# A hybrid decoder step on one core: the norms' sums of squares as two rounded matmuls, one weight unit later, and the low parts of the token differences issued one at a time

## The chip, the cores and the metric

The kernel runs on one core of one Trainium2 chip. The metric is the device time of one execution in microseconds (us); a smaller number is better.

## The reference

One inference step through two decoder layers, for 512 new tokens of one sequence and 4 new tokens of each of 8 running sequences (544 tokens in all, 1024 features). Each layer has a SwiGLU feed-forward network (FFN) with a half-step residual, a token mixer (gated linear attention in layer 0, HGRN2 in layer 1), a second FFN, and a gated embedding of a per-layer input. Ahead of each of these eight, and once at the end, stands an RMS norm:

```python
def rms_norm(x, w):
    xf = x.astype(jnp.float32)
    y = xf * lax.rsqrt(jnp.mean(xf * xf, axis=-1, keepdims=True) + RMS_EPS)
    return (y * w.astype(jnp.float32)).astype(x.dtype)

def swiglu(h, w_gu, w_down):
    gate, up = jnp.split(h @ w_gu, 2, axis=-1)
    return (jax.nn.silu(gate) * up) @ w_down
...
    for li in range(DEPTH):
        h = h + 0.5 * swiglu(rms_norm(h, ffn1_norm[li]), ffn1_w_gu[li], ffn1_w_down[li])
        u = rms_norm(h, mix_norm[li])
        ...
        h = h + m
        h = h + 0.5 * swiglu(rms_norm(h, ffn2_norm[li]), ffn2_w_gu[li], ffn2_w_down[li])
        gate = jax.nn.sigmoid(rms_norm(h, ple_norm[li]) @ ple_w_gate[li])
        h = h + gate * (p[li] @ ple_w_proj[li])
```

## The kernel before

All operands are float32, kept with features on the partitions and the 544 tokens along the free axis, in two halves of 272. A product of two float32 operands is made from three products of rounded operands (type fp32r): each operand is split in a high part (rounded by ScalarE) and a low part (the rest, subtracted by VectorE), and TensorE adds high x high, low x high and high x low in PSUM. Weights come in units of 128x1024 through a ring of four slots: SyncE loads a unit, ScalarE makes its high part (`high`, L1111), VectorE its low part (`low`, L1655), and TensorE uses it in `products` (L564): 8 feature tiles x 3 parts x 2 halves, 48 matmuls of 128x272. `low` runs up to two units ahead (`ahead`).

A norm's gain is multiplied into the token features ahead of the matmul, its reciprocal root is multiplied in when the result leaves PSUM, so TensorE can start a stage before the norm is done. The squares are made by ScalarE (in `t_gate` and `t_up` by turns), added up over the eight feature tiles by POOL in `ssq` (L2321), and summed over the partitions by TensorE with a matrix of ones: the function `norm(e)` of TensorE's block (L590), two float32 matmuls of 128x272, which the profile shows as four instructions; `by_token` adds five small ones (L594) for the mixers' values. ScalarE's `norm(e)` loads the activation table (L1146), then makes `rstd` by a logarithm (L1150) and an exponential (L1155). Norm `e` counts 0 to 7: FFN, mixer, FFN, embedding gate, and the same for layer 1. TensorE calls `norm` after the first unit of a stage; in the first FFN after the third, and there the sums come from tokens in `t_gate`. The next unit that would overwrite the norm's PSUM banks (pair 4 and 5; 2 and 3 in the first FFN) waits for `rstd_done`.

An FFN (`ffn(F)`, F = 0 to 3) makes its first two pairs of gate and up units plainly (`chunk(0)`, `chunk(1)`, four units). For the other 20 pairs it uses a scheme of seven block products (L635, 12 matmuls each) on halves of the features and tokens, with sums of weight blocks (`w_sums`: S3 and S1 in `sums` L1724, S2 in `sum2` L1734, S4 in `sum4` L1742) and differences of token blocks (`u_diffs`: T1, T2, T3, T4, made in float32 by VectorE in `diffs`, L1691 to L1701, high parts by ScalarE L1257, low parts by VectorE in `diffs_low`, L1709). TensorE's order for pair k is: product 0; for k > 0 the last product (5) of pair k-1; product 4 (T2); 1; 2 (T3); 3 (T1); 6 (T4). Product 4 waits for ScalarE's copy of product 0 within PSUM, product 3 for a second such copy (`part_copy`, L1210). The low parts of a pair's weights are made in five steps (`low_part(k, 0)` to `(k, 4)`, L1751: the unit itself, S2, S3 and S1, a corner, S4), their high parts by ScalarE (S4's at L1202).

Each engine runs its own instruction list in order, with waits on semaphores; the order is written by hand. What matters around the change:

- VectorE at an FFN's start: two `low`, `diffs`, then for F > 0 `gate_out(0)` (L1682, needs `rstd`), `diffs_low`, `sums(0)`, `sum2(0)`, `low_part(0, 0)`; for F = 0 `sums(0)`, `sum2(0)`, `diffs_low`, `gate_out(0)`, `low_part(0, 0)`. Then `low_part(0, 1)`, `gate_out(1)`, `low_part(0, 2)`, `low_part(0, 3)`, `sum4(0)`, `low_part(0, 4)`, `sums(1)`, `sum2(1)`, `low_part(1, 0)`, and so on.
- ScalarE at an FFN's start for F > 0: two `high`, four quarter copies, `norm(e)`, the four high parts of the differences, `high_rows(0)`, `up_out(0)`, `silu(0)` and then the high parts of the sums, copies and `silu(1)`; `high_sum4(0)` stands ahead of the second `part_copy`.
- POOL multiplies gate and up (L2334) once `silu` is through.
- `t_gate` and `t_up` hold squares, then gate and up; POOL clears part of `t_up` in the mixers once the squares are added.

Of the kernel before, what the change touches and what calls it, by code (L numbers as in the profile page):

```python
# [18 lines left out]
ALU = mybir.AluOpType  # L19
# [133 lines left out]
def _build(nc, a, o, ctx):  # L153
# [13 lines left out]
    ones = sb("ones", [P, P])  # L167
# [9 lines left out]
    ssq = sb("ssq", [P, T])  # L177
    tG = sb("t_gate", [P, T])
# [71 lines left out]
    def gain_row(e):  # L250
# [9 lines left out]
        "out_state dve_const pool_const ident_made x_turned h_done uh_done sq_done u_done ssq_added norm_mm "  # L260
# [147 lines left out]
    def norm_bank(e):  # L408
        return 4 if e else 2
# [138 lines left out]
    def _(pe):  # L548
# [33 lines left out]
        def norm(e, by_token=False):  # L582

            pe.wait_ge(s["ssq_added"], 8 * e + 8)
            pe.wait_ge(s["h_done"], 8 * e + 7)
            if e == 0:
                pe.wait_ge(s["up_evicted"], 1)
            sums = ssq if e else tG
            for hf in range(2):
                mm = pe.matmul(ps[:, norm_bank(e) + hf, 0:HALF], ones[:, :], sums[:, hf * HALF:(hf + 1) * HALF], start=True, stop=True)  # L590
            if by_token:
                for c in range(5):
                    t0 = c * P if c < 4 else LASTTILE
                    mm = pe.matmul(ps[:, 4, 300 + c:301 + c], ssq[:, t0:t0 + P], ones[:, 0:1], start=True, stop=True)  # L594
            mm.then_inc(s["norm_mm"], 1)

        def ffn(F):
# [3 lines left out]
            def chunk(f):  # L601
                bank = 4 * f
                if f == 0 and e == 0:
                    pe.wait_ge(s["h_done"], 5)
                elif f == 0:
                    pe.wait_ge(s["h_done"], 8 * e + 6)
                else:
                    pe.wait_ge(s["h_done"], 8 * e + 8)
                    if e:
                        pe.wait_ge(s["rstd_done"], e + 1)  # L610
                for up in range(2):
                    n = base + 2 * f + up
                    unit_ready(n)
                    products(n % RING, KT_D, 0, KT_D, bank + 2 * up, UH, UL,
                             before=wait_u(e) if f == 0 else None).then_inc(s["mm_units"], 1)
                    if up == 0 and f == (0 if e else 1):
                        norm(e)
                    if e == 0 and f == 0 and up == 0:
                        vectors()
                    if e == 0 and f == 1 and up == 0:  # L620
                        pe.wait_ge(s["vec_made"], 2)
# [26 lines left out]
            for k in range(NK):  # L648
# [10 lines left out]
                if k == 0:  # L659
                    pe.wait_ge(s["diff_lo"], 4 * F + 4)  # L660
# [4 lines left out]
                pe.wait_ge(s["sum_lo"], nth(F, 5, k, 3))  # L665
                product(2, *diff(T3), b + 3, True)
                pe.wait_ge(s["part_copied"], nth(F, 3, k, 2))
                product(3, *diff(T1), b + 1, False)
                pe.wait_ge(s["sum_lo"], nth(F, 5, k, 4))
                product(6, *diff(T4), b + 2, False)  # L670
# [21 lines left out]
        def feature_tile(gr, j, n):  # L692
# [4 lines left out]
            elif gr.g == 0 and j == 2:  # L697
                pe.wait_ge(s["h_done"], 8 * e + 8)
                pe.wait_ge(s["rstd_done"], e + 1)
                pe.wait_ge(s["feat_out"], gr.feat0 + j - 1)  # L700
# [15 lines left out]
            elif 2 <= j < gr.nfeat:  # L716
                pe.wait_ge(s["feat_out"], gr.feat0 + j - 1)
# [8 lines left out]
            if j == 0 and gr.g == 0:  # L726
# [266 lines left out]
        def ple(l):  # L993
            n = START["ple", l]
            e = 4 * l + 3
            for i, m in enumerate(PLE_ORDER):
# [10 lines left out]
                if m == 0:  # L1007
                    norm(e)

# [7 lines left out]
                    mm.then_inc(s["p_turned"], 1)  # L1017
                if m is None:
# [18 lines left out]
        pe.wait_ge(s["dve_const"], 1)  # L1037
# [62 lines left out]
    def _(act):  # L1100
# [43 lines left out]
        def norm(e, by_token=False):  # L1144

            act.preload_act_table_set("natural_log_exp_and_others")  # L1146
            act.wait_ge(s["norm_mm"], e + 1)
            if by_token:
                act.activation(rstdT[:, :], ps[:, 4, 300:305], ACT.Ln, bias=consts[:, 0:1], scale=1.0 / D).then_inc(s["ln_done"], 1)
# [500 lines left out]
    def _(dve):  # L1650
# [10 lines left out]

        def tile_low(e, m):
# [9 lines left out]
        def ffn(F):  # L1672
# [11 lines left out]
            def diffs():  # L1684
# [4 lines left out]
                for i in range(KH):  # L1689
                    dve.wait_ge(s["b11_made"], 4 * F + i + 1)  # L1690
                    dve.scalar_tensor_tensor(out=td(T1, i), in0=H[:, i, t2], scalar=gains[:, gain_row(e), i:i + 1],  # L1691
                                             in1=SUM[:, i, 0:HALF], op0=ALU.mult, op1=ALU.subtract).then_inc(s["diff_u"], 1)
                for i in range(KH):
# [10 lines left out]
            def diffs_low():  # L1704

                dve.wait_ge(s["diff_u"], 16 * F + 16)
                for i, (t, sign) in enumerate(((T1, -1.0), (T2, -1.0), (T3, 1.0), (T4, -1.0))):
                    dve.wait_ge(s["diff_hi"], 4 * F + i + 1)
                    dve.scalar_tensor_tensor(out=TD[:, t, 1, :], in0=TDF[:, t, 1, :], scalar=sign,  # L1709
                                             in1=TD[:, t, 0, :].bitcast(F32), op0=ALU.mult, op1=ALU.subtract)\  # L1710
                       .then_inc(s["diff_lo"], 1)
# [81 lines left out]
            if e:  # L1793
                gate_out(0)
                diffs_low()
# [3 lines left out]
            else:  # L1799
                sums(0)  # L1800
                sum2(0)
                diffs_low()
                gate_out(0)
                low_part(0, 0)
            low_part(0, 1)
            gate_out(1)
            for k in range(NK):
                if k:
                    out21(k - 1)
                low_part(k, 2)  # L1810
                low_part(k, 3)
                sum4(k)
                if k:
# [72 lines left out]
        def features(gr):  # L1886
# [10 lines left out]
            for j, (dst, h, scale) in enumerate(dests):  # L1897
# [11 lines left out]
                ahead(n)  # L1909
                if gr.gi == 1 and j == 1:  # L1910
# [287 lines left out]
        def ple(l):  # L2198
# [9 lines left out]
            for i, m in enumerate(PLE_ORDER):  # L2208
# [3 lines left out]
                if m == 0:  # L2212
                    dve.wait_ge(s["p_turned"], l + 1)
# [37 lines left out]
        dve.memset(ones[:, :], 1.0).then_inc(s["dve_const"], 1)  # L2251
# [61 lines left out]
    def _(pool):  # L2313
# [23 lines left out]
        def mix(gr):  # L2337
# [7 lines left out]
            if gr.g == 0:  # L2345
                pool.wait_ge(s["ssq_added"], 8 * gr.norm + 8)
# [97 lines left out]
```

## Time and profile before

| | |
|---|---|
| median of three runs | 2256.8 us (2255.14 to 2256.95) |
| the profiled execution: its time, its span | 2256.46 us, 2254.7 us |
| TensorE matmuls busy, weight loads busy | 2238.1 us (99%), 2188.1 us (97%) |
| VectorE, ScalarE, POOL busy | 1577.7, 1093.8, 395.6 us |
| granted TensorE clock, mean | 0.996 of full speed |

PE is TensorE, PEld its weight loads, DVE VectorE, ACT ScalarE, POOL GpSimd, SP SyncE. The span is from the first to the last instruction of the profiled execution; 1.8 us of its time lie outside it. The chain of waits follows the work that ended last back from the last instruction. Times in rows are us from the span's start; a start in a timeline can lie a little before the end of the instruction ahead, since an engine's instructions overlap at their edges.

### The profile page before, as it was taken

To read this page: it belongs to the slowest core of one execution; us is meant where nothing else is said; L and a number is where in the kernel's file an instruction comes from. 1 tells how busy PE (TensorE), PEld (TensorE's weight loads), DVE (VectorE), ACT (ScalarE), POOL (GpSimd) and SP (SyncE) were. 2 spreads that over 40 slices of the span, in tenths; PEclk is the share of its full clock that TensorE was granted. 3 is DMA by queue.
4 is the path that set the end of the run, shared out by engine and by line. 5 is a ranking of instruction groups with operands and counts; after the bars stand their busy time and mean duration, and the time that the engine had idled before them with its cause. 6 is when DMAs were issued, how large, how long until landed. Compare 5 with 4: busy or idle time off the path is not lost.

```text
span 2254.7 us, 41882 instructions
## 1 busy us (share of the span) xinstructions
PE 2238.1 (99%) x17570; PEld 2188.1 (97%) x17570; DVE 1577.7 (70%) x2136; ACT 1093.8 (49%) x1581; POOL 395.6 (18%) x271
## 2 busy tenths in 40 slices
PE   9999999999999999999999999999999999999998
PEld 9999999988899999999999999998999999999998
DVE  7888833657578888535788884359678688886344
ACT  7555523353545555423655562265465565555234
POOL 3222101112111221000222210005022212220001
PEclk9999999999999999999999999999999999999998
DMA  4333422324242333333233333322332333333231
GB/s 135 111 96 95 117 82 83 92 68 127 66 136 75 104 104 101 94 97 91 63 111 94 107 97 98 93 76 57 97 114 76 99 94 94 108 99 108 81 103 41
DMA packets 387338, 213.36 MB, mean 95 GB/s; under 512 B 7007, under 2 KB 381438, under 8 KB 387150
## 3 DMA queue, kind: packets, MB, share of 16 engines
q1 hardware_dynamic: 386928, 210.59, 32.9%
q8 instruction: 139, 2.28, 0.4%
q14 instruction: 49, 0.40, 0.1%
q10 hardware_dynamic: 190, 0.05, 0.0%
q0 software_dynamic: 32, 0.03, 0.0%
HBM read 198.98 MB, written 11.67 MB: 93 GB/s over the span
## 4 chain that ended last, share of the span: by engine, by line
PE 95%; ACT 2%; DVE 2%; issue 1%; DMA 0%; SPq 0%; POOL 0%; ACTq 0%; DVEq 0%
PE ps L564 46%; PE ps L635 37%; PE ps L769 5%; PE ps L807 2%; PE ps L867 1%; PE ps L927 1%; PE ps L942 1%; PE ps L898 1%; PE ps L848 1%; PE ps L783 0%; DMA w_raw<-in_ffn_w_gu_dram 0%; DVE w_low L1751 0%; PE ps L914 0%; PE ps L881 0%; PE ps L590 0%
## 5 line engine op out<-in xcount | busy, mean ns | idle before, releaser
L635 PE MATMUL ps<-u_diffs,w_high 128*128 128x272 f32 x2560 | 487.3, 287 | 2.2 <-DVE w_low L1751 1.7
L635 PEld LDWEIGHTS ps<-u_diffs,w_high 128*128 128x128 f32 x2560 | 401.6, 188 | 3.1 <-issue 3.0
L635 PE MATMUL ps<-u_diffs,w_low 128*128 128x272 f32 x1280 | 368.8, 288 | 0.0
L1655 DVE TENSOR_TENSOR w_low<-w_raw,w_high 128x1024 fp32r<-128x1024 f32 x205 | 262.8, 1299 | 92.3 <-ACT w_high L1111 92.0
L2334 POOL TENSOR_TENSOR hidden<-t_gate,t_up 128x544 f32<-128x544 f32 x84 | 191.5, 2280 | 714.9 <-ACT t_gate L1233 714.9
L564 PE MATMUL ps<-hid_high,w_high 128*128 128x272 f32 x1408 | 290.5, 287 | 0.0
L564 PE MATMUL ps<-hid_high,w_low 128*128 128x272 f32 x1408 | 289.5, 288 | 0.0
L564 PE MATMUL ps<-hid_low,w_high 128*128 128x272 f32 x1408 | 289.2, 287 | 0.0
L635 PE MATMUL ps<-u_high,w_low 128*128 128x272 f32 x960 | 278.3, 290 | 0.0
L635 PE MATMUL ps<-u_low,w_high 128*128 128x272 f32 x960 | 275.8, 287 | 0.0
L635 PE MATMUL ps<-u_high,w_high 128*128 128x272 f32 x960 | 275.3, 287 | 0.3 <-DVE w_low L1751 0.3
L1111 ACT ACTIVATE w_high<-w_raw 128x1024 fp32r<-128x1024 f32 x205 | 210.7, 1051 | 106.6 <-PE ps L564 77.3
L564 PE MATMUL ps<-u_high,w_high 128*128 128x272 f32 (+2 forms) x1168 | 245.2, 291 | 2.2 <-DVE u_low L1668 1.7
L564 PE MATMUL ps<-u_high,w_low 128*128 128x272 f32 (+2 forms) x1168 | 241.6, 288 | 0.0
L564 PE MATMUL ps<-u_low,w_high 128*128 128x272 f32 (+2 forms) x1168 | 240.4, 287 | 0.0
L635 PEld LDWEIGHTS ps<-u_diffs,w_low 128*128 128x128 f32 x1280 | 240.4, 188 | 0.0
L1751 DVE TENSOR_TENSOR w_low<-w_sums,w_high 128x512 fp32r<-128x512 f32 (+1 forms) x240 | 208.8, 870 | 21.7 <-ACT w_high L1202 20.6
L1136 ACT ACTIVATE u_high<-h_resid,vectors 128x544 fp32r<-128x544 f32 x48 | 36.1, 752 | 379.3 <-DVE h_resid L1851 322.5
L564 PEld LDWEIGHTS ps<-hid_low,w_high 128*128 128x128 f32 x1408 | 220.1, 188 | 0.0
L564 PEld LDWEIGHTS ps<-hid_high,w_low 128*128 128x128 f32 x1408 | 219.3, 189 | 0.0
L564 PEld LDWEIGHTS ps<-hid_high,w_high 128*128 128x128 f32 x1408 | 219.2, 188 | 0.0
L564 PEld LDWEIGHTS ps<-u_high,w_high 128*128 128x128 f32 x1168 | 184.5, 188 | 5.6 <-DVE u_low L1668 2.3
(280 smaller groups left out, 4218.9 us busy)
## 6 DMA issues: line engine op xcount, KB each, us to landing
w_raw<-in_ffn_w_gu_dram SPq DMA_DIRECT2D x176, 512.0 KB, 5.1
w_raw<-in_ffn_w_down_dram SPq DMA_DIRECT2D x64, 512.0 KB, 3.9
w_raw<-in_hgrn_w_in_dram SPq DMA_DIRECT2D x32, 512.0 KB, 4.1
w_raw<-in_gla_w_in_dram SPq DMA_DIRECT2D x25, 512.0 KB, 4.0
w_raw<-in_ffn_w_down_dram SPq DMA_DIRECT2D x32, 384.0 KB, 4.3
w_raw<-in_ple_w_gate_dram SPq DMA_DIRECT2D x16, 512.0 KB, 4.8
states_s<-in_state_gla_dram SPq DMA_DIRECT2D x8, 512.0 KB, 5.0
out_gla_s_dram<-states_s SPq DMA_DIRECT2D x8, 512.0 KB, 4.0
```

Source lines behind the costliest of these rows:

```text
L564: mm = pe.matmul(ps[:, bank + hf, 0:t1 - t0], weights(slot, w0 + k, wk, m0, P, kw), x[:, kk - w0, t0:t1], start=(kk == 0 and part == 0), s ...
L635: mm = pe.matmul(ps[:, bank, 0:HALF], half_slot(w, base, h)[:, k * P:(k + 1) * P], x(k), start=start and k == 0 and part == 0, stop=k == K ...
L769: mm = pe.matmul(ps[:, V_BANKS[c], :], x[:, kk, t0:t0 + P], w[:, n % RING, k * 512:(k + 1) * 512], start=(kk == 0 and part == 0), stop=(kk ...
L807: mm = pe.matmul(ps[:, b0 + x // 4, (x % 4) * P:(x % 4 + 1) * P], KTb[:, l % 2, x * P:(x + 1) * P], QTb[:, l % 2, x * P:(x + 1) * P], star ...
L848: mm = pe.matmul(ps[:, c % 2, h * gr.V:(h + 1) * gr.V], KD[:, h * NCH + c, :], V[:, c, h * gr.V:(h + 1) * gr.V], start=True, stop=True)
L867: pe.matmul(ps[:, 4 + j, c * P:(c + 1) * P], V[:, c, j * P:(j + 1) * P], AT[:, h * NCH + c, :], start=(c == 0), stop=False, skip_group_che ...
L898: mm = pe.matmul(ps[:, 4 + j, c * P:(c + 1) * P], ST[:, c - 1, j * P:(j + 1) * P], chunk_of(Q, h * NCH + c), start=False, stop=(c == NCH - ...
L1111: act.activation(WH[:, slot, :], RAW[:, slot, :], ACT.Copy).then_inc(s["hi_made"], 1)
L1136: act.activation(flat_of(UH, m), flat_of(H, m), ACT.Copy, scale=gain_of(e, m)).then_inc(s["uh_done"], 1)
L1655: dve.tensor_tensor(WL[:, slot, :], RAW[:, slot, :], WH[:, slot, :].bitcast(F32), ALU.subtract)\
L1751: dve.tensor_tensor(half_slot(WL, base, h, n), src, half_slot(WH, base, h, n).bitcast(F32), ALU.subtract)\
L2334: pool.tensor_tensor(HID[:, f, :], tG[:, :], tU[:, :], ALU.mult).then_inc(s["hid_mul"], 1)
```

## The change

`norm` sums the squares of norms 1 to 7 with matmuls on rounded operands. ScalarE copies `ssq` rounded into a high part, VectorE subtracts it for a low part (`ssq_low`), and TensorE runs the ones matrix, now of type fp32r, over both, four matmuls of 128x272 into the same two banks. The parts lie where `t_gate` and `t_up` lie. Norm 0 keeps its float32 matmuls, and `by_token` its five. TensorE's `norm` comes after the second unit of a stage instead of the first (norm 0 stays); in the embedding gates after the transposes of the token input. Its PSUM banks become 6 and 7 for norms 2, 4, 5 and 6, so the unit that waits for `rstd_done` is one later as well. `diffs_low` is cut in single steps, T2, T3, T1, T4, spread over VectorE's list, and TensorE waits for each ahead of the product that uses it. POOL's clearing of `t_up` waits for the norm's matmuls.

```diff
-    ones = sb("ones", [P, P])
+    with ExitStack() as region:
+        ones_set = sb("ones_set", [P, P], F32, region)
+    ONES = sb("ones", [P, P], F32R)
+    ones = ONES[:, :].bitcast(F32)
...
     ssq = sb("ssq", [P, T])
+    with ExitStack() as region:
+        SSQ_PARTS = [sb(nm, [P, T], F32R, region) for nm in ("ssq_high", "ssq_low")]
...
     def norm_bank(e):
-        return 4 if e else 2
+        return (2, 4, 6, 4, 6, 6, 6, 4)[e]
...
             pe.wait_ge(s["ssq_added"], 8 * e + 8)
-            pe.wait_ge(s["h_done"], 8 * e + 7)
             if e == 0:
+                pe.wait_ge(s["h_done"], 7)
                 pe.wait_ge(s["up_evicted"], 1)
-            sums = ssq if e else tG
-            for hf in range(2):
-                mm = pe.matmul(ps[:, norm_bank(e) + hf, 0:HALF], ones[:, :], sums[:, hf * HALF:(hf + 1) * HALF], start=True, stop=True)
+                for hf in range(2):
+                    mm = pe.matmul(ps[:, norm_bank(e) + hf, 0:HALF], ones[:, :], tG[:, hf * HALF:(hf + 1) * HALF], start=True, stop=True)
+            else:
+                pe.wait_ge(s["h_done"], 8 * e + 8)
+                pe.wait_ge(s["ssq_lo"], e)
+                for i, x in enumerate(SSQ_PARTS):
+                    for hf in range(2):
+                        mm = pe.matmul(ps[:, norm_bank(e) + hf, 0:HALF], ONES[:, :], x[:, hf * HALF:(hf + 1) * HALF],
+                                       start=(i == 0), stop=(i == 1))
...
                     pe.wait_ge(s["h_done"], 8 * e + 8)
-                    if e:
-                        pe.wait_ge(s["rstd_done"], e + 1)
                 for up in range(2):
                     n = base + 2 * f + up
+                    if f and up and e:
+                        pe.wait_ge(s["rstd_done"], e + 1)
...
-                    if up == 0 and f == (0 if e else 1):
+                    if (f, up) == ((0, 1) if e else (1, 0)):
                         norm(e)
...
                 if k == 0:
-                    pe.wait_ge(s["diff_lo"], 4 * F + 4)
+                    pe.wait_ge(s["diff_lo"], 4 * F + 1)
...
                 pe.wait_ge(s["sum_lo"], nth(F, 5, k, 3))
+                if k == 0:
+                    pe.wait_ge(s["diff_lo"], 4 * F + 2)
                 product(2, *diff(T3), b + 3, True)
                 pe.wait_ge(s["part_copied"], nth(F, 3, k, 2))
+                if k == 0:
+                    pe.wait_ge(s["diff_lo"], 4 * F + 3)
                 product(3, *diff(T1), b + 1, False)
                 pe.wait_ge(s["sum_lo"], nth(F, 5, k, 4))
+                if k == 0:
+                    pe.wait_ge(s["diff_lo"], 4 * F + 4)
                 product(6, *diff(T4), b + 2, False)
...
             elif gr.g == 0 and j == 2:
                 pe.wait_ge(s["h_done"], 8 * e + 8)
-                pe.wait_ge(s["rstd_done"], e + 1)
-                pe.wait_ge(s["feat_out"], gr.feat0 + j - 1)
...
             elif 2 <= j < gr.nfeat:
+                if j == 3:
+                    pe.wait_ge(s["rstd_done"], e + 1)
                 pe.wait_ge(s["feat_out"], gr.feat0 + j - 1)
...
-            if j == 0 and gr.g == 0:
+            if j == 1 and gr.g == 0:
                 norm(e, True)
...
                 if m == 0:
-                    norm(e)
...
                     mm.then_inc(s["p_turned"], 1)
+                    norm(e)
...
             act.preload_act_table_set("natural_log_exp_and_others")
+            if e:
+                act.wait_ge(s["ssq_added"], 8 * e + 8)
+                act.activation(SSQ_PARTS[0][:, :], ssq[:, :], ACT.Copy).then_inc(s["ssq_hi"], 1)
             act.wait_ge(s["norm_mm"], e + 1)
...
+        def ssq_low(e):
+
+            dve.wait_ge(s["ssq_hi"], e)
+            dve.tensor_tensor(SSQ_PARTS[1][:, :], ssq[:, :], SSQ_PARTS[0][:, :].bitcast(F32), ALU.subtract).then_inc(s["ssq_lo"], 1)
...
                                              in1=SUM[:, i, 0:HALF], op0=ALU.mult, op1=ALU.subtract).then_inc(s["diff_u"], 1)
+                if e:
+                    ssq_low(e)
...
             diffs()
             if e:
                 gate_out(0)
-                diffs_low()
+                diff_low(1, T2, -1.0)
                 sums(0)
                 sum2(0)
                 low_part(0, 0)
             else:
                 sums(0)
                 sum2(0)
-                diffs_low()
+                diff_low(1, T2, -1.0)
                 gate_out(0)
                 low_part(0, 0)
             low_part(0, 1)
+            diff_low(2, T3, 1.0)
             gate_out(1)
             for k in range(NK):
                 if k:
                     out21(k - 1)
                 low_part(k, 2)
+                if k == 0:
+                    diff_low(0, T1, -1.0)
                 low_part(k, 3)
                 sum4(k)
+                if k == 0:
+                    diff_low(3, T4, -1.0)
...
+                if gr.g == 0 and j == 0:
+                    ssq_low(gr.norm)
...
                 if m == 0:
+                    ssq_low(e)
                     dve.wait_ge(s["p_turned"], l + 1)
...
-        dve.memset(ones[:, :], 1.0).then_inc(s["dve_const"], 1)
+        dve.memset(ones_set[:, :], 1.0).then_inc(s["dve_const"], 1)
+        dve.wait_ge(s["dve_const"], 1)
+        dve.tensor_copy(ONES[:, :], ones_set[:, :]).then_inc(s["dve_const"], 1)
...
             if gr.g == 0:
-                pool.wait_ge(s["ssq_added"], 8 * gr.norm + 8)
+                pool.wait_ge(s["norm_mm"], gr.norm + 1)
```

`diff_low(i, t, sign)` is the body of the old loop in `diffs_low` for one T.

## Rows read from the trace of the kernel before

**Rows 1.** The page's chain that ended last, by engine.
```profile
PE 95%; ACT 2%; DVE 2%; issue 1%; DMA 0%; SPq 0%; POOL 0%; ACTq 0%; DVEq 0%
```
**Rows 2.** The same chain in order of time (start, us, what): norms, a unit.
```profile
391.69 0.92 PE ps L590 x4
...
462.47 6.02 PE ps L564 x48
...
1037.99 0.92 PE ps L590 x4
...
1102.81 1.18 PE ps L590 x4
```
**Rows 3.** The same chain in the first FFN, from the second gate eviction.
```profile
43.66 0.71 DVE t_gate L1682
44.37 2.91 DVE w_low L1751 x2
47.28 0.61 DVE w_sums L1742
...
47.98 0.64 ACT w_high L1202
...
48.64 0.06 DVE w_low L1751
...
51.11 1.23 DVE w_low L1751
...
52.48 7.63 PE ps L635 x59
```
**Rows 4.** TensorE's timeline, second FFN, product 4 of pair 0.
```profile
691.26 0.49 PE L635 MATMUL ps<-u_diffs,w_high 128*128 128x272 f32 x2 [0.56 <-DVE w_low L1751]
```
**Rows 5.** VectorE's timeline, second FFN (start, us, line, operation, count).
```profile
677.89 6.08 DVE L1709 SCALAR_TENSOR_TENSOR u_diffs<-u_diffs_full,u_diffs 128x1088 fp32r<-128x1088 f32 x4
...
689.28 0.72 DVE L1682 TENSOR_TENSOR t_gate<-ps,rstd 128x544 f32<-128x544 f32 x1 [1.71 <-issue]
...
691.05 0.69 DVE L1751 TENSOR_TENSOR w_low<-w_raw,w_high 128x512 fp32r<-128x512 f32 x1
691.65 0.69 DVE L1742 TENSOR_TENSOR w_sums<-w_sums,w_raw 128x512 f32<-128x512 f32 x1
693.10 1.17 DVE L1751 TENSOR_TENSOR w_low<-w_sums,w_high 128x512 fp32r<-128x512 f32 x1 [0.76 <-ACT w_high L1202]
...
696.05 1.22 DVE L1751 TENSOR_TENSOR w_low<-w_raw,w_high 128x1024 fp32r<-128x1024 f32 x1
```
**Rows 6.** ScalarE's timeline, first FFN, the exponential of norm 0.
```profile
38.06 0.66 ACT L1155 ACTIVATE rstd<-rstd 128x544 f32<-128x544 f32 x1
```
**Rows 7.** VectorE: durations by line (ns min/median/max); a group (busy us, mean ns).
```profile
L1709 DVE SCALAR_TENSOR_TENSOR u_diffs<-u_diffs_full,u_diffs x16: 1281/1286/2479, 34.4 to 1822.2; 128x1088 fp32r<-128x1088 f32 x16
...
L2234 DVE TENSOR_TENSOR p_low<-p_feat,p_high 128x544 fp32r<-128x544 f32 x4 | 2.7, 719 | 0.0
```
**Rows 8.** The token input of the embedding gates: issues and landing times.
```profile
L529 SPq DMA_DIRECT2D p_tok<-in_p_sample_dram x2: 499/502/504, 1033.9 to 2174.7; - x2
...
DMA to landing us min/median/max: 3.8/3.9/4.0
```
**Rows 9.** TensorE's timelines, third FFN: second unit's first weight load; product 0.
```profile
1103.89 0.30 PEld L564 LDWEIGHTS ps<-u_high,w_high 128*128 128x128 f32 x2 [0.33 <-DVE w_low L1655]
...
1122.13 0.36 PE L635 MATMUL ps<-u_high,w_high 128*128 128x272 f32 x1
```
**Rows 10.** VectorE's timeline, first FFN.
```profile
34.45 4.89 DVE L1709 SCALAR_TENSOR_TENSOR u_diffs<-u_diffs_full,u_diffs 128x1088 fp32r<-128x1088 f32 x4
...
45.42 1.86 DVE L1751 TENSOR_TENSOR w_low<-w_raw,w_high 128x512 fp32r<-128x512 f32 x1
```
**Rows 11.** TensorE's timeline, first FFN, product 3 of pair 0.
```profile
48.95 0.52 PE L635 MATMUL ps<-u_diffs,w_high 128*128 128x272 f32 x2
```
**Rows 12.** POOL's timeline, first FFN, the second product of gate and up.
```profile
45.36 1.36 POOL L2334 TENSOR_TENSOR hidden<-t_gate,t_up 128x544 f32<-128x544 f32 x1 [2.18 <-ACT t_gate L1233]
```

More of the change, by code:

```diff
@@ L259, in _build @@
         "raw0 raw1 raw2 raw3 hi_made lo_made mm_units pc masks_made tail_zero const_dma norm_in x_in x_in0 x_in1 x_in2 x_in3 w_gkup_in p_in s0_in out_y "
-        "out_state dve_const pool_const ident_made x_turned h_done uh_done sq_done u_done ssq_added norm_mm "
+        "out_state dve_const pool_const ident_made x_turned h_done uh_done sq_done u_done ssq_added ssq_hi ssq_lo norm_mm "
         "b11_made diff_u diff_hi diff_lo sums_made sum_hi sum_lo prod_mm part_copied prod_out down_scaled "
@@ L593, in norm @@
                     t0 = c * P if c < 4 else LASTTILE
-                    mm = pe.matmul(ps[:, 4, 300 + c:301 + c], ssq[:, t0:t0 + P], ones[:, 0:1], start=True, stop=True)
+                    mm = pe.matmul(ps[:, norm_bank(e), 300 + c:301 + c], ssq[:, t0:t0 + P], ones[:, 0:1], start=True, stop=True)
             mm.then_inc(s["norm_mm"], 1)
@@ L1035, in turn @@
                                 src[0:T_SAMPLE, 4, m * P:(m + 1) * P], ident[0:T_SAMPLE, 0:T_SAMPLE])
-        pe.wait_ge(s["dve_const"], 1)
+        pe.wait_ge(s["dve_const"], 2)
         for i in range(20):
@@ L1146, in norm @@
             act.preload_act_table_set("natural_log_exp_and_others")
+            if e:
+                act.wait_ge(s["ssq_added"], 8 * e + 8)
+                act.activation(SSQ_PARTS[0][:, :], ssq[:, :], ACT.Copy).then_inc(s["ssq_hi"], 1)
             act.wait_ge(s["norm_mm"], e + 1)
             if by_token:
-                act.activation(rstdT[:, :], ps[:, 4, 300:305], ACT.Ln, bias=consts[:, 0:1], scale=1.0 / D).then_inc(s["ln_done"], 1)
+                act.activation(rstdT[:, :], ps[:, norm_bank(e), 300:305], ACT.Ln, bias=consts[:, 0:1], scale=1.0 / D).then_inc(s["ln_done"], 1)
             act.activation(halves(rstd[:, :]), pair(norm_bank(e)), ACT.Ln, bias=consts[:, 0:1], scale=1.0 / D).then_inc(s["ln_done"], 1)
@@ L1702, in diffs, with diff_low @@
                                              in1=td(T2, i), op0=ALU.mult, op1=ALU.subtract).then_inc(s["diff_u"], 1)
-            def diffs_low():
+            def diff_low(i, t, sign):
                 dve.wait_ge(s["diff_u"], 16 * F + 16)
[L1707 to L1711, printed above, removed]
+                dve.wait_ge(s["diff_hi"], 4 * F + i + 1)
+                dve.scalar_tensor_tensor(out=TD[:, t, 1, :], in0=TDF[:, t, 1, :], scalar=sign,
+                                         in1=TD[:, t, 0, :].bitcast(F32), op0=ALU.mult, op1=ALU.subtract)\
+                   .then_inc(s["diff_lo"], 1)
             def sums(k):
```

## The prediction, made before the changed kernel was run

> **What bounds the kernel now.** I read the chain of waits by engine first: TensorE holds 95% of it [rows 1], so a change counts only where it shortens TensorE's own stream or moves a wait that TensorE meets. Then the same chain in order of time [rows 2], for the pieces that the change touches. A unit of 48 matmuls on rounded operands takes 6.02 us, 0.125 each; the four matmul instructions of a norm's sum on f32 take 0.92, 0.23 each. Last the four FFN starts, where ScalarE and VectorE feed TensorE with little in hand. In the first FFN the chain is not TensorE's but VectorE's from 43.66 to 52.48 [rows 3]: gate eviction, two lows, sum S4, over ScalarE's high part of S4 to its low, the next pair's sums and low, and only then product 0 of pair 1. Whatever is put into that stretch of VectorE moves TensorE one for one. In the later FFNs TensorE waits at the same product start for ScalarE's copy of product 0 (0.56 us before product 4, which the profile puts down to a low that is not even asked for there [rows 4]); the lows of the token differences had ended at 677.89 + 6.08 = 683.97, some 7 us before [rows 5]. So waiting for one low at a time removes no wait that exists.
>
> **The change, part by part.** The sum is made against the profiled execution, 2256.5 us (its span 2254.7 and 1.8 around it), 0.3 under the median of 2256.8.
>
> 1. **Two rounded matmuls for one f32.** Four instructions stay four, at 4 x 0.125 = 0.50 for 0.92 [rows 2]: -0.42 for each of seven norms. The matmul with the low part repeats shape and type of the high one, so I price them alike. For both mixers and both embedding gates I take the whole: -1.68.
>
> 2. **ScalarE's rounding of the sums and VectorE's difference.** One activation of 128x544, 0.66 [rows 6], and one two-input operation, 0.72 [rows 7], per norm. ScalarE would otherwise only wait for the norm there; VectorE does its difference between the first and second set of token differences. Cover: the whole unit of 6.02 by which the norm is now later. Cost 0; without the cover 1.4 per norm. Behind the norm ScalarE's high parts of the differences, the first silu and VectorE's first gate slip by 6.02 - 0.42 = 5.6, but two units, 12 us, still lie between the norm and product 0: 0 of a possible 1 for each of three FFNs. The ones are copied once at the start, while TensorE waits for its input: 0.
>
> 3. **One unit later, in the mixers.** The norm's result is asked for by the fourth unit instead of the third, so one unit lies between, as before. That unit must now also cover VectorE's second feature eviction (0.7 us, as one of that size takes [rows 7]) and one low. I take 0 of a possible 1 each. POOL's clearing of the key tile waits for the norm too; it is used after all features, so 0.
>
> 4. **In the embedding gates** the token transposes come before the norm and start 0.92 earlier. Their tile's last transfer is issued at 1033.9 and lands 3.8 to 4.0 later [rows 8], at 1037.7 to 1037.9; the unit ahead ends at 1037.99 [rows 2]. So 0, at worst some tenths.
>
> 5. **One unit later, in the third FFN.** There the old norm filled a wait: the next unit's first weight load stood idle until the low of its weights, and began at 1103.89 [rows 9]; the sum had ended by then. Moved behind that unit, the norm's 0.50 is no longer hidden. Three units on, product 0 comes at 1103.89 + 3 x 6.02 + 0.50 = 1122.45 instead of 1122.13 [rows 9]: +0.3, not -0.42.
>
> 6. **The lows of T3, T1 and T4 in the first FFN.** The four took 34.45 to 39.34 [rows 10], and VectorE's next step needed the reciprocal roots, made by ScalarE only at 38.06 + 0.66 [rows 6]. That shadow hid them; now it holds T2's alone. One is (4.89 - 0.08)/4 = 1.20. T3's goes ahead of the gate at 43.66, T1's and T4's between the lows and sums behind it, all in the chain of rows 3. Only the pause between S4's sum and its low (47.89 to 48.64 [rows 3], 0.75) takes some back: 3 x 1.20 - 0.75 = 2.85, taken as **+2.8** on product 0 of pair 1 at 52.48. A second way agrees: the two lows ahead of S4, T3's and T1's, delay ScalarE's second partial copy, and product 3 at 48.95 [rows 11], by 2.4; that is the lower bound.
>
> 7. **The same lows in FFNs two to four.** The gate eviction that opens the stretch is tied to TensorE and starts at 689.28 less 0.42. From there the next pair's low ended 696.05 + 1.22 - 689.28 = 7.99 later [rows 5]. Add T1's and T4's lows (2.40), take off the pause that T4's fills (0.75): 9.64, so 698.5. POOL's product of gate and up falls into this stretch. Before, part of that was pause; it stretched one low by 1.17 - 0.69 = 0.5 [rows 5]. With the pause gone it can stretch up to 1.2, the difference between the longest and the median low [rows 7], or 0.7 more: 699.2. TensorE is free for pair 1 at 691.26 - 0.42 + 60 x 0.125 = 698.4, before at 698.8. So the start comes 0.1 early to 0.5 late; I take +0.1 for the second and fourth, and with the norm's 0.3 and the same 0.5 of delay, +0.8 for the third.
>
> Sum: -1.68 + 2.8 + 0.1 + 0.8 + 0.1 = **+2.1**, which gives 2258.6.
>
> **A rule beside the trace.** VectorE's two-input operations are held while POOL runs: the low at 45.42 took 1.86 instead of 0.69 after POOL began at 45.36 [rows 5, 10, 12], and the four lows of rows 5 took 6.08 instead of 4.89. [...]
>
> **Rivals.**
> - *No stretch.* POOL's products fall where VectorE does not need the port. Then the first FFN loses 2.8 - (1.86 - 0.69) = 1.6, the second and fourth keep -0.42, the third +0.3: 1.6 - 0.84 + 0.3 - 1.68 = -0.6, 2255.9. Against it: POOL starts right after the activation of the gate, and VectorE is then in an unbroken row of lows.
> - *All cover holds.* TensorE's own stream alone: 7 x -0.42 = -2.9, 2253.5. It needs the three lows of the first FFN to cost nothing, against rows 3.
> - *Slower.* In FFNs two to four the second partial copy turns late, as in the first: product 3 waits for ScalarE, which stands behind S4's sum. From the gate to the end of S4 it was 691.65 + 0.69 - 689.28 = 3.06 [rows 5]; with T1's low and 0 to 0.7 of stretch S4 ends at 693.1 to 693.8. Product 3 can follow 1.06 behind, as it did in the first FFN (48.95 after 47.89 [rows 3, 11]), so at 694.2 to 694.9, and is due at 691.26 - 0.42 + 36 x 0.125 = 695.3: 0.4 in hand at the worst. It decides from a further 0.4 on, for instance if both of POOL's products fall between gate and S4; then each of the three loses about 1.1 more: 2.1 + 3.3 = +5.4, 2261.9.
> - *The change doesn't do what it says.* If the rounded ones run at the f32 rate, seven gains of 0.42 are gone: +5.0, 2261.5. Against it: every product with the same shape runs at 0.125 [rows 2].
>
> **How the numbers follow.** Two runs of this kernel can't be told apart within about 0.2%, 4.5 us. Forecast 0.60; no stretch 0.17; all cover 0.08; slower 0.09; f32 rate 0.03; the rest 0.03. The range goes from 2254.3, which leaves out most of "all cover", to 2261.0, which leaves out the last cases: the first FFN's 2.4 to 2.8, the others' -0.1 to +0.5 each and a mixer that loses 1 are inside. Slower by over 0.2% is 2261.3 and more: the slower rival, the f32 rate and half of the rest, 0.10 with part of the rival short of it. Faster by over 0.2%, under 2252.3, has no case but the rest: 0.03. Same: 0.87.
>
> **What would show it.** Norm matmuls in four pieces of some 0.50 in the chain; in the first FFN product 3 near 51.4 and pair 1 near 55.3; in the second a wait of up to 0.8 before pair 1; VectorE idle before 38.7, where the lows were. Wrong I am if pair 1 of the first FFN starts before 54, or if mixers or gates show a new wait of TensorE on the reciprocal roots or the token tile.

## The result, and the profile after

The changed kernel takes 2259.0 us (median of 20 runs, 2257.3 to 2262.4); the kernel before, run beside it on the same chip, takes 2256.4 (20 runs, 2252.7 to 2258.8). The ratio is 1.0015 with a 95% interval of 1.0008 to 1.0021. Forecast were 2258.6, a range of 2254.3 to 2261.0, and "same" within 0.2%: all three held. The sum behind them held less well, as the traces show: two terms were too small, and in this pair of traces the end of the kernel gave back about as much by something that the change doesn't do.

The profiled execution after takes 2258.8, its span 2257.0, 2.3 more than before. Its chain by engine answers to [rows 1]; VectorE has 3% instead of 2%:

```profile
PE 95%; DVE 3%; ACT 2%; issue 1%; ACTq 0%; DVEq 0%
```

The chain of the changed kernel in order of time (start, us, what), at the norms of the first mixer, the second FFN and the first embedding gate, for [rows 2]:

```profile
401.07 0.50 PE ps L600 x4
401.57 1.01 PE ps L605 x10
402.58 12.10 PE ps L569 x96
...
679.21 0.50 PE ps L600 x4
...
1043.17 0.70 PE ps L600 x4
```

A norm's four matmuls take 0.50 where they took 0.92, and TensorE goes straight on to the next unit: no new wait on the reciprocal roots. The gate's 0.70 ends behind the small transposes and goes straight on as well.

The same chain in the first FFN, for [rows 3]:

```profile
45.50 0.71 DVE t_gate L1706
46.21 1.13 DVE w_low L1776
47.34 2.37 DVE u_diffs L1734
49.71 0.60 DVE w_low L1776
50.31 0.60 DVE w_sums L1767
50.92 0.82 DVE u_diffs L1734
...
52.04 0.68 DVE w_low L1776
52.72 1.15 DVE w_sums L1749
...
54.50 1.23 DVE w_low L1776
55.87 4.25 PE ps L646 x32
```

Between the second gate eviction and pair 1 there now stand two lows of token differences (L1734). From the gate's start to pair 1 it is 10.37 us; it was 52.48 - 43.66 = 8.82, so 1.55 of the loss lies here. A third low, T3's, ended just ahead of the gate, which starts 1.84 later than before: 0.65 of that comes from the start of the kernel, the rest is this low. TensorE's timeline of the changed kernel at product 4 and product 3 of the first FFN, at pair 1 of the second, at the second unit and at pair 1 of the third, for [rows 4, 9, 11]:

```profile
44.94 0.37 PE L646 MATMUL ps<-u_diffs,w_high 128*128 128x272 f32 x1 [0.56 <-ACT ps L1229]
...
51.98 0.52 PE L646 MATMUL ps<-u_diffs,w_high 128*128 128x272 f32 x2 [2.29 <-ACT ps L1229]
...
702.20 0.36 PE L646 MATMUL ps<-u_high,w_high 128*128 128x272 f32 x1 [0.60 <-DVE w_low L1776]
...
1106.83 0.39 PE L569 MATMUL ps<-u_high,w_high 128*128 128x272 f32 x1 [1.29 <-DVE w_low L1674]
...
1136.10 0.36 PE L646 MATMUL ps<-u_high,w_high 128*128 128x272 f32 x1 [0.60 <-DVE w_low L1776]
```

Product 3 waits 2.29 for ScalarE's second partial copy, as item 6 described; before, it waited for nothing. Each later FFN has a wait of 0.60 ahead of pair 1 that was not there before.

**Where the time went.** From each trace I took the end of the same eight matmuls (the last one of a product or a unit, or of the first third of the output's transposes), and the end of the span. The table has each less the same end in the kernel before, in us; that kernel's own times head the columns. Along a row, a step between columns is what the stages between them cost.

| trace | first unit, FFN 1: 23.12 | pair 1, FFN 1: 54.22 | unit behind norm, mixer: 405.69 | pair 1, FFN 2: 700.53 | unit behind gate: 1046.95 | pair 1, FFN 3: 1133.68 | unit behind norm, mixer: 1485.02 | first output transposes done: 2241.06 | span's end: 2254.73 |
|---|---|---|---|---|---|---|---|---|---|
| changed | +0.65 | +3.39 | +3.00 | +3.42 | +2.93 | +4.17 | +3.74 | +3.55 | +2.25 |
| changed, again | +0.49 | +3.21 | +2.68 | +3.11 | +2.63 | +3.92 | +3.48 | +3.08 | +1.66 |
| first FFN's lows back | +0.40 | +0.39 | -0.13 | +2.02 | +1.59 | +2.86 | +2.43 | +2.87 | +1.42 |
| warm start | +0.02 | +3.41 | +2.89 | +3.33 | +2.90 | +4.18 | +3.75 | +3.42 | +3.42 |
| f32 norms | +0.22 | +2.95 | +2.86 | +5.45 | +5.49 | +7.18 | +7.18 | +6.66 | +5.75 |
| other FFNs' lows back | +0.23 | +2.96 | +2.58 | +3.82 | +3.49 | +4.29 | +4.00 | +1.63 | +1.64 |
| all lows back | +0.25 | +0.24 | -0.28 | +0.97 | +0.64 | +1.47 | +1.19 | -1.34 | -3.14 |
| the same, warm start | -0.20 | -0.21 | -0.73 | -1.18 | -1.63 | -0.79 | -1.07 | -1.45 | -3.26 |
| the same, third norm back | -0.09 | -0.09 | -0.62 | -1.07 | -1.48 | -1.44 | -1.72 | -4.72 | -4.70 |

For the changed kernel: 0.65 at the start, 2.74 in the first FFN, then up and down, and 1.30 given back in the last 14 us. Some 0.1 us of slow drift lies in several long stretches where nothing differs.

### The profile page after: what moved, and what is told of

It is laid out like the page before. It is cut to its first block, busy times and chain, and to the rows that moved or that the text cites. A ratio compares the mean times of both kernels' runs of the same rounds, so it can differ in the third digit from the quotient of the medians.

```text
span 2257.0 us, 41922 instructions
## 1 busy us (share of the span) xinstructions
PE 2234.9 (99%) x17570; PEld 2186.5 (97%) x17570; DVE 1584.6 (70%) x2144; ACT 1095.0 (49%) x1588; POOL 393.9 (17%) x271
## 4 chain that ended last, share of the span: by engine, by line
PE 95%; DVE 3%; ACT 2%; issue 1%; ACTq 0%; DVEq 0%
PE ps L569 46%; PE ps L646 36%; PE ps L786 5%; PE ps L824 2%; PE ps L884 1%; PE ps L944 1%; PE ps L915 1%; PE ps L959 1%; DVE w_low L1776 1%; PE ps L865 1%; PE ps L800 0%; DVE u_diffs L1734 0%; PE ps L931 0%; PE ps L898 0%; PE ps L1055 0%
```

## The experiments

My theory after the result: the loss is made by VectorE's lows of token differences, 2.74 in the first FFN and about 0.9 in each other one, plus 0.65 of start; the norms give back 0.4 each. The rivals put the loss on the norms' later place, on the split's own work, or on scatter at the start.

**Lows back in the first FFN alone.**

```
 sums(0); sum2(0)
-diff_low(1, T2, -1.0)
+for i, (t, sign) in enumerate(((T1, -1.0), (T2, -1.0), (T3, 1.0), (T4, -1.0))):
+    diff_low(i, t, sign)
 gate_out(0)
...
-pe.wait_ge(s["diff_lo"], 4 * F + 1)
+pe.wait_ge(s["diff_lo"], 4 * F + (1 if F else 4))
```

The three later single steps are left out for F = 0.

> The changed kernel, but in the first feed-forward block all four low parts of token differences again stand together ahead of the gate's eviction, as before. Theory (three of them, 1.2 us each, were moved into the VectorE chain that TensorE waits for): product 3 comes about 3 us earlier than in the changed kernel (52.0), the first product of pair 1 at about 53.1 instead of 55.9, and the time falls by 2.5 to 2.8, to about 2256.3. Rival (the +2.6 is made by the start and by the norms that come a unit later; the first block would have ended late anyway): product 0 of pair 1 stays within 0.7 of 55.9 and the time falls by less than 0.7.

Measured: 2257.3 (11 runs), ratio to before 1.0004 (0.9995 to 1.0013). TensorE's timeline of this kernel at product 0 of pair 1:

```profile
52.87 0.36 PE L646 MATMUL ps<-u_high,w_high 128*128 128x272 f32 x1 [0.26 <-DVE w_low L1776]
```

In the table the first FFN costs +0.39 - 0.40 = 0.0 where it cost 2.74. Pair 1 comes at 52.87 where the theory had 53.1, product 3 at 49.34, 2.6 earlier where it had about 3. The time fell less than the rows (1.7 by the medians, 2.5 by the two ratios). In the trace one thing takes back a part: from 498.0 on, in the mixer, TensorE ran for a stretch at 1.2 GHz, where the changed kernel kept 2.4. The windows of this kernel (from:to, length, TensorE's busy time, granted clock, DMA):

```profile
490.00:496.00 6.00, 5.89 (x49) 1.00 0.00 0
496.00:502.00 6.00, 6.00 (x29) 0.72 0.00 0
```

and of the changed kernel:

```profile
496.00:502.00 6.00, 6.00 (x50) 1.00 0.00 0
```

The table gives its price: from -0.13 to +2.02 is 2.15, against 0.42 for the same columns of the changed kernel, so 1.7. That explains this trace and not the median: over all runs the mean granted clock is 0.9966 here and 0.9964 in the changed kernel. Why the median fell less than the rows is not shown; the intervals take in both.

**The warm-up no longer waits for the cast of the ones.**

```
-pe.wait_ge(s["dve_const"], 2)
+pe.wait_ge(s["dve_const"], 1)
 for i in range(20):
-    pe.matmul(ps[:, 5, 0:P], ones[:, :], ones[:, :], start=True, stop=True)
+    pe.matmul(ps[:, 5, 0:P], tG[:, 0:P], tG[:, 0:P], start=True, stop=True)
+pe.wait_ge(s["dve_const"], 2)
```

VectorE's memset fills the first 128 columns of `tG`, and the cast reads from there.

> The changed kernel, but TensorE's 20 warming matmuls read a tile that is filled by the first memset and no longer wait for the cast of the ones, which goes on beside them. Theory (the cast of 0.91 us delays the warm-up, and 0.65 us of it are left at product 4 of the first feed-forward block, 44.94 against 44.29 before, and are never given back): warm-up from about 1.1, product 4 at about 44.3, time lower by 0.5 to 0.7, about 2258.4. Rival (the start of the first block is set by the loads of x and of the weights, and the 0.65 is scatter between two runs): product 4 stays within 0.2 of 44.9 and the time is within 0.2 of the changed kernel's.

Measured: 2257.9 (11 runs), ratio 1.0010 (1.0001 to 1.0019). VectorE's timeline of the changed kernel at the start, which shows the cast:

```profile
0.91 0.17 DVE L2284 MEMSET ones<- 128x128 f32 x1 [0.91 <-PEq L2468]
1.11 0.91 DVE L2286 CAST ones<-ones 128x128 fp32r<-128x128 f32 x1
```

TensorE's timeline of the kernel with the warm start:

```profile
1.13 6.22 PE L1054 MATMUL ps<-t_gate 128*128 128x128 f32 x40 [1.13 <-DVE t_gate L2284]
...
44.29 0.36 PE L645 MATMUL ps<-u_diffs,w_high 128*128 128x272 f32 x1 [0.56 <-ACT ps L1229]
```

Product 4 comes at 44.29, to the hundredth where it came before the change. In the table the six traces whose warm-up waits for the cast have +0.22 to +0.65 at the first unit, the three that don't -0.20 to +0.02. So by the rows the cast costs some 0.2 to 0.8, not nothing. The same warm-up in TensorE's timelines of the kernel before, of the changed kernel, and of the last but one below, which has the warm start too:

```profile
1.13 6.21 PE L1039 MATMUL ps<-ones 128*128 128x128 f32 x40 [1.13 <-DVE ones L2251]
```
```profile
2.08 7.05 PE L1055 MATMUL ps<-ones 128*128 128x128 f32 x40 [2.08 <-DVE ones L2286]
```
```profile
1.13 7.13 PE L1054 MATMUL ps<-t_gate 128*128 128x128 f32 x40 [1.13 <-DVE t_gate L2287]
```

With the cast it starts 0.95 later. It also takes longer, 7.05 for 6.21, but so it does in two of the three traces with the warm start (7.13 and 7.25), so the cast is not shown to be the cause of that part. What counts is the warm-up's end. In the eight traces where it ends at 8.26 or later, the chain of waits runs through it, and the lag at the first unit is its end less 8.47, to 0.01. In the kernel before and in the one with the warm start alone it ends at 7.34 and 7.35; there the chain runs through the load of a weight unit, which lands at 12.14 and 12.17. So the rival is right in that the loads bound the start of these two.

In this trace the gain does not last: from 52.1 on, in the first FFN, TensorE's granted clock falls to 1.2 GHz for a stretch, the FFN costs 3.39 instead of 2.74, and pair 1 is as late as in the changed kernel. Just ahead of that fall TensorE had waited 2.29 for product 3, from 49.04 to 51.33: a wait that the change made. Where no such stretch lies there, as in the last two kernels below, the gain lasts. The time (1.1 less by the medians) agrees in sign, but its interval, some 2 us either way, can't tell this gain from none.

**Float32 norms at the new place.** The rounded copy and the difference are left out; the sums themselves are added in float32, as before the change.

```
-for i, x in enumerate(SSQ_PARTS):
-    for hf in range(2):
-        mm = pe.matmul(..., ONES[:, :], x[:, hf * HALF:(hf + 1) * HALF], start=(i == 0), stop=(i == 1))
+for hf in range(2):
+    mm = pe.matmul(..., ones[:, :], ssq[:, hf * HALF:(hf + 1) * HALF], start=True, stop=True)
```

> The changed kernel, but norms 1 to 7 add their sums of squares by two float32 matmuls, as before, at the changed kernel's place; the copy and the subtraction that split them are left out. Theory (each norm's pause of TensorE is 0.92 instead of 0.50, and nothing hides it): 7 x 0.42 = 2.9 more, about 2261.9. Rival (in the three feed-forward blocks the pause lies ahead of a wait of TensorE and costs nothing there; only mixers and gates count): 4 x 0.42 = 1.7 more at most, about 2260.5. A second rival (the split's copy and subtraction themselves cost time on ScalarE and VectorE, about as much as the matmuls give): within 0.5 of the changed kernel.

Measured: 2262.0 (8 runs), ratio 1.0027 (1.0017 to 1.0037). The chain of this kernel at the first mixer and the first gate:

```profile
400.49 0.92 PE ps L598 x4
401.41 1.01 PE ps L602 x10
...
1045.32 1.11 PE ps L598 x4
```

0.92 for 0.50 in the mixer, 1.11 for 0.70 in the gate: 0.42 and 0.41. Nothing covers it: in the table the second mixer costs 0.00 here (+7.18 to +7.18) and -0.43 in the changed kernel, and the third FFN 1.69 for 1.24. Both rivals fall: the FFNs count too, and the time went up by about 3, as 7 x 0.42 = 2.9 says, so the split's own work on ScalarE and VectorE does not eat what it gives. (Some 0.4 of the rise lies outside the profiled span, 2.1 us instead of 1.7, and is not explained.)

**Lows back in the second to fourth FFN.**

```
 gate_out(0)
-diff_low(1, T2, -1.0)
+for i, (t, sign) in enumerate(((T1, -1.0), (T2, -1.0), (T3, 1.0), (T4, -1.0))):
+    diff_low(i, t, sign)
 sums(0)
```

TensorE's product 4 waits for all four there, and the three later single steps are left out for F > 0.

> The changed kernel, but in the second to fourth feed-forward blocks all four low parts again stand together right behind the gate's first eviction. Theory (blocks 2 and 4 took 0.46 us more than before although the norm gives 0.42 back, so three lows in VectorE's chain cost about 0.9 there): 0.5 to 0.9 less in each block, 1.5 to 2.7 in all, about 2256.8. Rival (these blocks are late because the norm stands a unit later, so that ScalarE's logarithm and all that it does behind it start later; the place of the lows is no matter, there is idle time on VectorE ahead of them): within 0.4 of the changed kernel, and the wait of about 0.6 ahead of the first product of pair 1 stays.

Measured: 2257.2 (11 runs), ratio 1.0005 (0.9996 to 1.0013). VectorE's timeline of this kernel in the second FFN:

```profile
682.56 0.72 DVE L1706 TENSOR_TENSOR t_gate<-ps,rstd 128x544 f32<-128x544 f32 x1 [1.01 <-ACT rstd L1174]
683.54 4.90 DVE L1734 SCALAR_TENSOR_TENSOR u_diffs<-u_diffs_full,u_diffs 128x1088 fp32r<-128x1088 f32 x4 [0.26 <-ACT u_diffs L1276]
...
696.96 1.12 DVE L1776 TENSOR_TENSOR w_low<-w_sums,w_high 128x512 fp32r<-128x512 f32 x1 [0.76 <-ACT w_high L1221]
```

The four lows stand where VectorE has time, and the pause of 0.76 ahead of S4's low is back. TensorE's wait ahead of pair 1 is gone. In the changed kernel the stretch reads:

```profile
691.83 0.72 DVE L1706 TENSOR_TENSOR t_gate<-ps,rstd 128x544 f32<-128x544 f32 x1
...
693.60 1.28 DVE L1734 SCALAR_TENSOR_TENSOR u_diffs<-u_diffs_full,u_diffs 128x1088 fp32r<-128x1088 f32 x1
...
695.40 1.85 DVE L1767 TENSOR_TENSOR w_sums<-w_sums,w_raw 128x512 f32<-128x512 f32 x1
697.18 1.28 DVE L1734 SCALAR_TENSOR_TENSOR u_diffs<-u_diffs_full,u_diffs 128x1088 fp32r<-128x1088 f32 x1
...
700.84 1.22 DVE L1776 TENSOR_TENSOR w_low<-w_raw,w_high 128x1024 fp32r<-128x1024 f32 x1
```

Here two lows stand in the row, and S4's sum takes 1.85 instead of 0.68, held by POOL's product, which by POOL's timeline ran at the same time:

```profile
694.88 1.83 POOL L2369 TENSOR_TENSOR hidden<-t_gate,t_up 128x544 f32<-128x544 f32 x1 [4.75 <-ACT t_gate L1252]
```

The rival (the norm's place, not the lows) falls for the second FFN and the fourth: the norm stayed a unit later, and the wait is gone all the same. What the three lows cost is seen between product 4 of pair 0 and pair 1: the changed kernel's lag grows there from +2.55 (693.81 for 691.26 in [rows 4]) to +3.42, by 0.87; here it is +3.82 at both. In the third FFN the gain is smaller, as the last kernels show.

**The changed kernel again, beside three that keep the split norms.**

> The changed kernel once more, beside the three below, so that they can be compared on one chip. Theory and rival alike: about 2.6 above the kernel before. For its trace: the first product of pair 1 of the first block at about 55.9, and the wait of 0.60 ahead of it in blocks 2 to 4. Of the stretches at half clock the theory (they come where TensorE thins out, at chance) expects another set than the one that the first trace of this kernel shows; if the change itself makes them, they lie at the same places.

Measured: 2259.3 (11 runs), ratio 1.0017 (1.0008 to 1.0025): the result again. The waits came as expected: pair 1 of the first block at 55.69, and 0.60 ahead of pair 1 in each of the others. What I expected of the clock did not: its half-clock stretches start at 1604.1 and 2245.8, where the first trace of this kernel has 1604.4 and 2246.1. In two executions of one program they lie at the same places. Such stretches are not made by the change alone, though: the kernel before has one at 1601.7 and one at 2240.0, others have them at 497.6 to 501.0 or 610.2, and the last kernel below has none before 2235.4.

**All lows back, the split norms left.** Both edits above together.

> The changed kernel with all four low parts back in their old place in all four feed-forward blocks; the split norms alone are left of the change. Theory (2.74 in the first block and 0.87 in each of the other three, by the traces of the kernels with one half of them put back): 5.3 less than the changed kernel of the same call, so 1.4 below the kernel before: +0.65 at the start, -0.42 in each mixer and in blocks 2 and 4, -0.35 in each embedding gate, +0.37 in block 3. About 2254.7. Rival (the times of the two kernels with one half put back fell by only about 1.8 each, and that is what the lows cost): 3.6 less, 0.4 above the kernel before.

Measured: 2255.4 (11 runs), ratio 1.0000 (0.9992 to 1.0009), 3.9 below the changed kernel timed with it. By the time alone this is the rival's number; the interval takes in both. By the rows: the stages that the lows touch cost 0.0 in the first FFN instead of 2.72, and 0.83 in the third instead of 1.29. The second FFN's +1.25 (-0.28 to +0.97) holds a half-clock stretch from 497.6; the next kernel has none there and shows -0.45, instead of +0.43. With the same 0.88 in the fourth FFN that is 2.72 + 0.88 + 0.46 + 0.88 = 4.9 of the 5.3. What was mis-sized is the third FFN: putting the lows back gives 0.46 there, and TensorE gets a new wait ahead of product 0 of pair 0:

```profile
1123.59 0.36 PE L646 MATMUL ps<-u_high,w_high 128*128 128x272 f32 x1 [0.20 <-DVE w_low L1776]
```

**The same with the warm start.**

> As the kernel with all low parts back, and TensorE's warming matmuls no longer wait for the cast of the ones. Theory: another 0.4 to 0.7 less, about 2254.2, 2.0 below the kernel before; product 4 of the first block at 44.3. Rival (at the start nothing is gained that lasts): the same as without it, within 0.2.

Measured: 2254.7 (11 runs), ratio 0.9995 (0.9986 to 1.0004). At the first unit -0.20 for +0.25, so 0.45, and that difference stands unchanged until the other kernel's first half-clock stretch, as expected; product 4 comes at 44.09. The time fell by 0.7.

**The third FFN's norm back, by float32 and behind the first unit.**

```
 def norm_bank(e):
-    return (2, 4, 6, 4, 6, 6, 6, 4)[e]
+    return (2, 4, 6, 4, 4, 6, 6, 4)[e]
...
-if (f, up) == ((0, 1) if e else (1, 0)):
+if (f, up) == ((0, e != 4) if e else (1, 0)):
     norm(e)
```

Norm 4 also skips ScalarE's copy and VectorE's difference and adds `ssq` by two float32 matmuls, and the wait for its roots is one unit earlier again.

> As the kernel above, and the norm of the third feed-forward block alone again by float32 matmuls of the sums at its old place, behind the block's first unit, where TensorE waits for the next unit's low part anyway. Theory (moved a unit later it lies beside no wait; the row of the changed kernel's block 3 is 0.4 to 0.5 worse than before): 0.4 to 0.5 less than the kernel above, about 2253.7, the best of all. Rival (the third block's loss comes from ScalarE's copy and VectorE's subtraction, which make the second unit's low part late, or from nothing that the norm does): either the same gain with TensorE's wait of 1.29 ahead of the second unit gone, or none.

Measured: 2252.2 (11 runs), ratio 0.9987 (0.9978 to 0.9996), the best of all: faster than both kernels, 3.5 below the kernel before by the medians. The chain of this kernel in the third FFN:

```profile
1101.37 1.19 PE ps L597 x4
1102.55 18.22 PE ps L568 x144
```

The norm takes 1.19 here, more than twice the split one, and costs nothing: the next unit follows without a gap. The stage costs +0.04 in the table where the kernel above has +0.84, so 0.8, twice what I expected: besides the norm itself, the wait of 0.20 ahead of product 0 and what it brings are gone. The rival of a split that makes the second unit's low late falls by the trace of the kernel above: there the copy starts at 1105.49 and the difference at 1106.19, when that unit, begun at 1102.31, already runs. Not all of the 3.5 is owed to the edits: at the output's transposes TensorE is 4.7 early, of which the mixers, the gates and two FFNs make some 2.6 (0.3 to 0.5 each, with 0.1 of start). The other 2.1 come in the second mixer, and 1.7 of them at 1601.7, where the trace of before has a half-clock stretch and this one has none. Over its runs the mean granted clock is 0.9974, where the kernel before has 0.9964 and the kernel above 0.9965; so of the 2.5 by which it beats the kernel above, the rows give 0.8 to the edit, and the rest fits the higher clock (0.0009 of 2250 is about 2, an estimate). Whether the edit has a part in that clock is open.

## Why the prediction was right or wrong

The time was right, by a sum of which most terms held and two did not, and in part by luck: in the pair of traces the end of the kernel hid 1.3 of the loss.

- **Item 1, the norms.** Right: 0.50 in both mixers and the FFNs. The step in the table is -0.39 and -0.43 for the mixers. At the gates the lag goes from +3.27 just ahead of the first to +2.93 and from +4.05 to +3.66 at the second, so -0.34 and -0.39 for -0.42.
- **Item 2, the split's work: right; the ones' cast: wrong.** "The ones are copied once at the start, while TensorE waits for its input: 0" is the step that failed. TensorE does wait for its input, but the warm-up that fills this wait reads the ones, and so it starts at 2.08 instead of 1.13. The transposes of the tokens behind it begin 1.78 later: 0.95 by the later start, the rest by a longer warm-up, whose cause stays open. At the first unit 0.65 (0.49 in the second trace) is left. I had looked for who reads the ones in the norms and not for who reads them first.
- **Items 3 and 4, the unit later in mixers and gates.** Right: no wait of TensorE on the roots or on the token tile.
- **Item 5, the third FFN's norm.** Right in kind and in size: the moved norm lies beside no wait, and the lag grows from +2.93 to +3.29 at product 4 of pair 0, by 0.36 where I had 0.3. The last experiment undoes it. The FFN's other 0.88 belongs to item 7.
- **Item 6, the first FFN.** Right to a tenth: +2.8 predicted, 2.74 measured; product 3 is 51.98 - 48.95 = 3.03 later, of which 0.65 is the start: 2.38, the lower bound 2.4. VectorE's idle time ahead of the gate, 3.09 us up to 39.47, lies where the lows were. Undone alone, this edit costs 0.0. T1's low took 2.45, stretched by POOL, whose product ran from 47.05 for 1.52; T3's and T4's took 1.28. That stretch of 1.17 is not new: before, it lay on a weight's low (1.86 for 0.69 in [rows 10]), so the sum was right to add none.
- **Item 7, the lows in FFNs two to four.** The mechanism was right, the size at the end of its range: 0.87 for each by the rows, where the forecast put 0.5 (+0.1 with the norm's -0.42). +0.1 for the second and fourth became +0.42 and +0.45, and +0.8 for the third +1.24. The term that was too small is POOL's stretch: of a range of -0.1 to +0.5 I took +0.1, and S4's sum took 1.17 more, nearly the whole 1.2 that I gave as the longest. From the gate's start to the end of pair 1's low it is 702.06 - 691.83 = 10.23, where I had 9.64 and up to 0.7 more.
- **The rivals.** "No stretch" is out by that same row: a tensor_tensor on two float32 tiles was held (1.85 for 0.68) while POOL ran. "All cover holds" is out by the 2.74 of the first FFN. "Slower" did not come: in FFNs two to four no wait stands ahead of product 3, only the 0.60 ahead of pair 1. "Doesn't do what it says" is out by 0.50.

By the rows the change costs about 0.65 + 2.74 - 0.39 + 0.42 - 0.34 + 1.24 - 0.43 + 0.45 - 0.39 = 3.95, less 0.4 of drift, where I had 2.1; at the output's transposes TensorE was 3.55 late. The two ratios, 1.0015 and 1.0017, say 3.4 and 3.8, so they fit the rows better than the difference of the medians, 2.6, which their intervals take in as well. That the profiled span is only 2.25 longer comes from the end. TensorE's windows of the kernel before (from:to, length, busy time, granted clock, DMA), with the last wait and the small matmuls of the final norm in them:

```profile
2236.00:2240.00 4.00, 1.98 (x19) 1.00 0.01 2
2240.00:2244.00 4.00, 3.42 (x18) 0.50 0.00 0
```

and of the changed kernel:

```profile
2240.00:2244.00 4.00, 1.68 (x16) 1.00 0.00 0
2244.00:2248.00 4.00, 3.23 (x24) 0.76 0.01 2
```

Before, the clock fell to 1.2 GHz at 2240.0, 1.1 ahead of the table's point at the output's transposes; after, at 2246.1, 1.5 behind it. From that point to the end the kernel takes 13.7 where the clock falls 0.9 to 1.1 ahead of it (four of the ten traces) and 11.9 where it falls 2.2 to 2.3 behind it (two, where it also rises again for 3.4 us); the other four lie between, in that order. So 1.3 of the loss was hidden there in this one pair of traces. How much of it the medians hold is not shown.

## What to carry to other kernels

Before an operation is put off to "when it is needed", look at what its engine does at that later moment: here four lows cost nothing in a shadow and up to 2.7 us in a row of VectorE steps that TensorE waited for. A slow instruction inside a wait is cheaper than a fast one outside of it: the third FFN's norm at 1.19 beat the split one at 0.50. When a constant is made in two steps, look for its first reader, not its most important one.

## What the runs showed of the hardware that I had not expected

TensorE's granted clock fell to 1.2 GHz for short stretches inside the kernel, once or twice in nine of the ten traces: in the first mixer (starting at 497.6, 498.0, 501.0 or 610.2), in the second (1600.2 to 1605.1), once in the first FFN (52.1), and in one trace nowhere before the end. In the mixers TensorE was busy without a break when it fell, with small matmuls: in the kernel with the first FFN's lows back, 8 of 32x32 and 16 of 128x32 ran from 494.23 to 497.2, and the clock fell at 498.0. The changed kernel ran the same ones from 497.38 to 500.3 at 2.4 GHz throughout. In the first FFN the fall followed the wait of 2.29 for product 3; in four other traces with a wait of that size there was none. The places differ between nearly equal programs and agree within 0.3 us in two traces of one. In the first mixer a stretch costs 1.7 us: the table's steps of +2.15, +1.25 and +1.24 (first FFN's lows back, all back, the others' back) stand against +0.42, -0.45 and -0.45 in kernels with the same edits in that part and no such stretch. That is more than most edits of this study are worth, and it makes single times a poor judge of them; what decides where a stretch falls was not settled.
